# Stick-breaking attention on one core: split scores, a one-pass mask, projection portions around the turning

## What was changed

The projected q and k are no longer kept in float32: ScalarE writes a rounded part (`q_hi`, `k_hi`, float32r) and VectorE the rest (`q_lo`, `k_lo`) by a subtraction from the bank. The scores are three float32r products (hi hi, hi lo, lo hi) in place of one float32 product. The mask and its identity are float32r. A step takes all `stay` sigmoids before its `beta` sigmoids, and the scan waits for the former alone. The 24 matmuls of a projection group are cut anew over three places: ahead of the turning, between its second and third part, and behind it, ahead of `values`. v is kept once and not twice, its turning comes last in step 0, and `stay` lies in unused tiles of `cat`.

```diff
         pieces = raw[:].rearrange("p a k n -> p (a k n)").rearrange("p (j n) -> p j n", n=T)
         with ExitStack() as front:
             w = dict(raw=pieces[:, 0:3].rearrange("p j (k n) -> p j k n", n=P), v=pieces[:, 3],
+                     sb_v=pieces[:, 6].rearrange("p (t n) -> p t n", n=P), sb_wT=pieces[:, 7],
                      q=pieces[:, 4:8:2], k=pieces[:, 5:8:2])
             w["in"] = [sem(f"sbw_in{j}") for j in range(3)]
             w.update((n, sem(f"sb_{n}")) for n in ("hi_done", "lo_done", "projd"))
...
     nc, sb, sem, ps, a, ident = (k[n] for n in ("nc", "sb", "sem", "ps", "a", "ident"))
     w_raw, w_hi, w_lo, w_in_s, hi_done, lo_done, projd = (w[n] for n in ("raw", "hi", "lo", "in", "hi_done", "lo_done", "projd"))
     q_f, k_f, v_f = w["q"], w["k"], w["v"]
-    v = sb("v", [P, 2, NT, P], F32, c)
-    stay = sb("stay", [P, 2, 2, T], F32, c)
+    v, wT = w["sb_v"], (sb("wT0", [P, T], F32, c), w["sb_wT"])
+    stay = cat[:, 4:8, :].rearrange("p (b h) n -> p b h n", b=2)
     beta = sb("beta", [P, 2, 2, T], F32, c)
     prod = sb("prod", [P, 2, T + 1], F32, c)
-    wT = sb("wT", [P, 2, T], F32, c)
-    never = sb("never", [P, P], F32, c)
-    names = "sb_qkv sb_z sb_sig sb_scan sb_w sb_turn sb_copied sb_pv sb_cat sb_one".split()
-    (qkv_done, z_done, sig_done, scan_done, w_done, turned, copied,
-     pv_done, cat_done, one) = (sem(n, c) for n in names)
+    never, eye = (sb(n, [P, P], F32R, c) for n in ("never", "eye"))
+    never_f = wT[0][:, 0:P]
+    q_hi, k_hi, q_lo, k_lo = (sb(n, [P, 2, T], F32R, c) for n in ("q_hi", "k_hi", "q_lo", "k_lo"))
+    names = "sb_qkv sb_lo sb_z sb_stay sb_beta sb_scan sb_w sb_turn sb_copied sb_pv sb_cat sb_one sb_mask".split()
+    (qkv_done, lows_done, z_done, stay_done, beta_done, scan_done, w_done, turned, copied,
+     pv_done, cat_done, one, mask_made) = (sem(n, c) for n in names)
     w_dram = a["w_in"][0].rearrange("(k p) c -> p k c", p=P)
     BANK_TURN, BANK_O, BANK_P = 4, 6, 7
 
...
     z_before = [sum(len(chunks(x)) for x in range(g)) for g in range(STEPS + 1)]
 
 
-    fill = {0: ((0, 12), (12, 24)), 1: ((0, 12), (12, 24)), 2: ((0, 12), None), 3: ((12, 24), None),
-            4: ((0, 12), None), 5: ((12, 24), None), 6: ((0, 12), (12, 24)), 7: ((0, 12), (12, 24))}
+    fill = {0: ((0, 12), None, (12, 24)), 1: (None, None, (0, 24)), 2: ((0, 7), None, (7, 12)),
+            3: ((12, 16), (16, 20), (20, 24)), 4: ((0, 4), (4, 8), (8, 12)), 5: ((12, 16), (16, 20), (20, 24)),
+            6: ((0, 12), (12, 16), (16, 24)), 7: ((0, 12), None, (12, 24))}
     group_at = {0: 0, 1: 1, 2: 2, 3: 2, 4: 3, 5: 3, 6: 4, 7: 5}
     split_at = {0: 4, 2: 5, 6: 6}
 
     def parts(g):
         return [(h, s, min(s + 4, block_of(g) + 1)) for h in range(2) for s in range(0, block_of(g) + 1, 4)]
+
+    def lows(n):
+
+        p, m = divmod(n, 6)
+        return 4 * p + min(m, 4) if p < SB_PAIRS else 4 * SB_PAIRS
 
 
     turns, n = {}, 0
...
         @block.gpsimd
         def _(pool):
             pool.memset(prod[:, :, T:T + 1], 1.0).then_inc(one, 1)
-            pool.memset(never[:], 0.0).then_inc(one, 1)
+            pool.memset(never_f, 0.0).then_inc(one, 1)
             pool.wait_ge(one, 2)
-            pool.affine_select(out=never[:], in_=never[:], compare_op=ALU.is_gt, fill=-1e30, base=0,
+            pool.affine_select(out=never_f, in_=never_f, compare_op=ALU.is_gt, fill=-1e30, base=0,
                                pattern=[[-1, P]], channel_multiplier=1).then_inc(one, 1)
 
         @block.scalar
...
                 src = bank(k, BANK_O + n % 2 if p == 0 else BANK_P)
                 dst = (q_f[:, p % 2], k_f[:, p % 2], v_f[:])[j]
                 scale = DK ** -0.5 if p == SB_PAIRS and j == 0 else 1.0
-                act.activation(dst[:, hf * HALF:(hf + 1) * HALF], src, ACT.Copy, scale=scale).then_inc(qkv_done, 1)
+                if p < SB_PAIRS and j < 2:
+                    dst = (q_hi, k_hi)[j][:, p % 2]
+                dst = dst[:, hf * HALF:(hf + 1) * HALF]
+                act.activation(dst, src, ACT.Copy, scale=scale).then_inc(qkv_done, 1)
 
             def copy_v(p):
                 for m in range(2):
                     r = turns["v", p] + m
                     act.wait_ge(turned, r + 1)
-                    act.activation(v[:, p % 2, 4 * m:4 * m + 4, :].rearrange("p t n -> p (t n)"),
+                    if p:
+                        act.wait_ge(pv_done, NT * p)
+                    act.activation(v[:, 4 * m:4 * m + 4, :].rearrange("p t n -> p (t n)"),
                                    bank(k, BANK_TURN + r % 2), ACT.Copy).then_inc(copied, 1)
 
             def sigmoids(g):
                 b = g % 2
+                if g >= 2:
+                    act.wait_ge(scan_done, 2 * g - 2)
                 for n, (s, e) in enumerate(chunks(g)):
                     c = z_before[g] + n
                     act.wait_ge(z_done, c + 1)
-                    if n == 0 and g >= 2:
-                        act.wait_ge(scan_done, 2 * g - 2)
-                        act.wait_ge(turned, turns[g - 2] + len(parts(g - 2)))
-                    z = ps[:, 2 * (c % 2):2 * (c % 2) + 2, 0:e - s]
-                    act.activation(stay[:, b, :, s:e], z, ACT.Sigmoid, scale=-SCALE).then_inc(sig_done, 1)
-                    act.activation(beta[:, b, :, s:e], z, ACT.Sigmoid, scale=SCALE).then_inc(sig_done, 1)
+                    act.activation(stay[:, b, :, s:e], ps[:, 2 * (c % 2):2 * (c % 2) + 2, 0:e - s], ACT.Sigmoid,
+                                   scale=-SCALE).then_inc(stay_done, 1)
+                if g >= 2:
+                    act.wait_ge(turned, turns[g - 2] + len(parts(g - 2)))
+                for n, (s, e) in enumerate(chunks(g)):
+                    c = z_before[g] + n
+                    act.activation(beta[:, b, :, s:e], ps[:, 2 * (c % 2):2 * (c % 2) + 2, 0:e - s], ACT.Sigmoid,
+                                   scale=SCALE).then_inc(beta_done, 1)
 
             def copy_w(g):
                 for m, (h, s, e) in enumerate(parts(g)):
...
                     act.wait_ge(turned, r + 1)
                     if m == 0 and g >= 1:
                         act.wait_ge(pv_done, g)
-                    act.activation(wT[:, h, s * P:e * P], bank(k, BANK_TURN + r % 2, (e - s) * P), ACT.Copy)\
+                    act.activation(wT[h][:, s * P:e * P], bank(k, BANK_TURN + r % 2, (e - s) * P), ACT.Copy)\
                        .then_inc(copied, 1)
 
             split_hi(0)
             split_hi(1)
+            act.wait_ge(one, 3)
+            act.activation(never[:], never_f, ACT.Copy).then_inc(mask_made, 1)
+            act.activation(eye[:], ident[:], ACT.Copy).then_inc(mask_made, 1)
             evict(0)
             evict(1)
             split_hi(2)
...
 
             def weights(g):
                 b, nk = g % 2, (block_of(g) + 1) * P
-                dve.wait_ge(sig_done, 2 * z_before[g + 1])
+                dve.wait_ge(stay_done, z_before[g + 1])
                 if g >= 1:
                     dve.wait_ge(w_done, g)
                 for h in range(2):
...
                     dve.tensor_tensor_scan(prod[:, h, T - nk:T][:, ::-1], x, x, 1.0, ALU.mult, ALU.bypass)\
                        .then_inc(scan_done, 1)
                 dve.wait_ge(scan_done, 2 * g + 2)
+                dve.wait_ge(beta_done, z_before[g + 1])
                 dve.tensor_tensor(beta[:, b, :, 0:nk], beta[:, b, :, 0:nk], prod[:, :, T + 1 - nk:T + 1],
                                   ALU.mult).then_inc(w_done, 1)
 
...
                 dve.wait_ge(pv_done, g + 1)
                 dve.tensor_copy(cat[:, p, i * P:(i + 1) * P], bank(k, BANK_O, P)).then_inc(cat_done, 1)
 
-            for t in range(4):
-                split_lo(t)
-            dve.wait_ge(one, 3)
+            def evict_lo(n):
+                p, m = divmod(n, 6)
+                j, hf = divmod(m, 2)
+                cols = slice(hf * HALF, (hf + 1) * HALF)
+                dve.wait_ge(qkv_done, n + 1)
+                dve.tensor_tensor((q_lo, k_lo)[j][:, p % 2, cols],
+                                  bank(k, BANK_O + n % 2 if p == 0 else BANK_P),
+                                  (q_hi, k_hi)[j][:, p % 2, cols].bitcast(F32), ALU.subtract).then_inc(lows_done, 1)
+
+            split_lo(0)
+            split_lo(1)
+            evict_lo(0)
+            evict_lo(1)
+            split_lo(2)
+            evict_lo(2)
+            evict_lo(3)
+            split_lo(3)
+            dve.wait_ge(one, 1)
             for g in range(STEPS + 1):
                 p, n = divmod(g, NT)
                 if g < STEPS:
                     weights(g)
                     if n in split_at and 3 * p + split_at[n] < TILES:
                         split_lo(3 * p + split_at[n])
+                if p + 1 < SB_PAIRS and group_at[n] < 4 and 24 in (part[1] for part in fill[n] if part):
+                    evict_lo(6 * (p + 1) + group_at[n])
                 if g >= 1:
                     evict_o(g - 1)
```

(42 more changed lines are left out.)

## The program it belongs to

```python
def stick_breaking_attention(q, k, v):   # 8 heads, 1024 positions, 64 per head
    scale = Dh ** -0.5
    def block(args):                     # one block of 128 queries
        i, q_i = args
        z = jnp.einsum('bhqd,bhkd->bhqk', q_i, k).astype(jnp.float32) * scale
        mask = key_pos[None, :] < q_pos[:, None]
        log_beta = jax.nn.log_sigmoid(z)
        log_one_minus = jnp.where(mask, jax.nn.log_sigmoid(-z), 0.0)
        later = lax.cumsum(log_one_minus, axis=3, reverse=True) - log_one_minus
        weights = jnp.where(mask, jnp.exp(log_beta + later), 0.0)
        return jnp.einsum('bhqk,bhkd->bhqd', weights.astype(v.dtype), v)
```

## Where the time went without the edit

| what | value |
|---|---|
| median of 3 runs | 1363.33 us (1356.03 to 1363.99) |
| the profiled execution: its own time, its span | 1365.12 us, 1363.5 us |
| busy over the span: TensorE, VectorE, ScalarE | 91%, 66%, 54% |
| matmuls of z, first start to last start | 70.4 to 348.3 us |
| 180 to 220 us: TensorE, VectorE, ScalarE busy | 37.03, 18.32, 17.30 us of 40 |
| granted TensorE clock from 100 to 340 us | 1.00 |

### One profiled run, no edit

How to read it: one execution, slowest core, us unless ns; L and a number is a source line. 1 busy time by engine, 2 the same in 40 slices (tenths; PEclk the granted TensorE clock), 3 DMA queues, 4 the chain that set the end, 5 groups by cost and what they waited for, 6 DMA issues and landing times. The chain is left out here.

```text
span 1363.5 us, 17957 instructions
## 1 busy us (share of the span) xinstructions
PE 1235.8 (91%) x6564; PEld 961.5 (71%) x6564; DVE 893.2 (66%) x831; ACT 742.5 (54%) x756; POOL 305.3 (22%) x270
## 2 busy tenths in 40 slices
PE   3999989898899997779965999999999999999975
PEld 2767767676588876568853777777777777777742
DVE  4145464636367329444375988988888988889825
ACT  6154554545353144212142877777877777777723
POOL 0000000000201002010043244444444444444400
PEclk9999999999899997579986999999999999999989
DMA  5210001010111002064317999999999999999847
GB/s 169 62 32 17 20 12 32 16 32 1 47 32 47 1 1 93 31 238 136 96 54 257 386 396 383 382 383 380 382 382 380 382 378 385 382 384 384 299 180 313
DMA packets 85840, 271.61 MB, mean 199 GB/s; under 512 B 14641, under 2 KB 48545, under 8 KB 61217
## 3 DMA queue, kind: packets, MB, share of 16 engines
q1 hardware_dynamic: 75760, 249.89, 49.5%
q0 software_dynamic: 8880, 16.87, 3.8%
q10 hardware_dynamic: 1152, 4.19, 0.8%
HBM read 253.91 MB, written 25.79 MB: 205 GB/s over the span
## 5 line engine op out<-in xcount | busy, mean ns | idle before, releaser
L1840 PE MATMUL ps<-w_high,x_hi 128*128 128x512 f32 x512 | 206.4, 403 | 4.8 <-DVE hid L1766 2.9
L1840 PE MATMUL ps<-w_high,x_lo 128*128 128x512 f32 x512 | 203.6, 398 | 0.0
L1840 PE MATMUL ps<-w_lower,x_hi 128*128 128x512 f32 x512 | 203.4, 397 | 0.0
L1107 POOL DMA_INDIRECT x_g<-h_dram,who x33 | 160.2, 4855 | 40.6 <-POOL who L1103 27.6
L1780 DVE TENSOR_TENSOR d_lo<-cat,d_hi 128x2048 fp32r<-128x2048 f32 x64 | 146.3, 2287 | 25.5 <-ACT d_hi L1701 25.5
L1752 DVE TENSOR_TENSOR w_lower<-w_raw,w_high 128x2048 fp32r<-128x2048 f32 x62 | 141.7, 2285 | 24.8 <-ACT w_high L1680 24.8
L1757 DVE TENSOR_TENSOR w_lower<-w_raw,w_high 128x2048 fp32r<-128x2048 f32 x64 | 143.4, 2279 | 0.0
L422 DVE TENSOR_TENSOR_SCAN prod<-stay 128x256 f32<-128x256 f32 (+7 forms) x64 | 83.4, 1345 | 91.0 <-ACT beta L373 91.0
L1686 ACT ACTIVATE w_high<-w_raw 128x2048 fp32r<-128x2048 f32 x62 | 118.8, 1917 | 25.6 <-PE ps L1840 25.6
L1701 ACT ACTIVATE d_hi<-cat 128x2048 fp32r<-128x2048 f32 x64 | 122.2, 1910 | 16.8 <-PEq L1187 13.3
L1680 ACT ACTIVATE w_high<-w_raw 128x2048 fp32r<-128x2048 f32 x62 | 118.3, 1908 | 0.0
(11 more groups left out here) (263 smaller groups left out, 2315.6 us busy)
## 6 DMA issues: line engine op xcount, KB each, us to landing
w_raw<-exp_w_gate SPq DMA_DIRECT2D x64, 1024.0 KB, 7.4
w_raw<-exp_w_up SPq DMA_DIRECT2D x64, 1024.0 KB, 9.3
cat<-exp_w_down SPq DMA_DIRECT2D x64, 1024.0 KB, 8.3
w_raw<-w_in SPq DMA_DIRECT2D x25, 512.0 KB, 3.8
xt<-x SPq DMA_DIRECT2D x8, 512.0 KB, 7.2
w_raw<-w_out SPq DMA_DIRECT2D x8, 512.0 KB, 5.4
x_g<-x SPq DMA_DIRECT2D x8, 512.0 KB, 3.9
x_dram<-cat SPq DMA_DIRECT2D x8, 512.0 KB, 4.9
```

What stands on the lines that cost most here:

```text
L1107: pool.indirect_dma_start(x_g[0:CAP, j, :], None, k["h2_dram"][:, :], bass.IndirectOffsetOnAxis(ap=who[j][0:CAP, 0:1], axis=0), bounds_che ...
L1840: mm = pe.matmul(out, x_[:, n // 3, :], w_[:, n // 3, :], start=(n == 0), stop=(n == 3 * KD - 1))
```

## Timing with the edit

Change in run time: -1.4%.

The changed kernel takes 1344.2 us (median of 4 runs, 1343.15 to 1345.54) against 1363.66 us of the kernel before (4 runs, 1356.03 to 1364.4). The ratio is 0.9861 with a 95% interval of 0.9836 to 0.9885: faster by 1.4%. The forecast was 1345 us (1330 to 1363).

The account below looks back on a forecast made before the run. The prediction took TensorE to set the pace of the stick-breaking stage. Savings of 6 (scores), 8 (mask) and 12 (waits) less 8 us of added cost gave 18 us, 1363 to 1345 us, range 1330 to 1363.

Parts of the forecast that it names:

- The bound: Stick-breaking stage: TensorE sets the pace, later stages start when it ends, so what is saved should reach the end.
- Scores: Score products: three float32r terms cost about 1.3 us where float32 took 1.7; 6 us less over four pairs.
- the feared case: Score products: the two heads' float32r products do not overlap, some 20 us more, time about 1372 us.
- Mask: Mask in single passes: should halve or better, 0.25 us saved in each of 32 steps, 8 us less.
- Waits on the copies: Turning of the weights: projection portions between and behind it hide most of 18.7 us of TensorE waits, say 12.
- The stall of about a microsecond: Longest steps: ScalarE copies turned parts only after all its sigmoids, so about a microsecond returns; within the 8 us charged.
- The earlier scan: Ahead of the turning: it gains back the weights' 2.9 us of slack, as the turning comes 1.9 us sooner.
- The late turning of v: First projection group: its eviction is delayed, some 1.5 us per pair, within the 8 us charged.

## Review

### Why the prediction held, and which of its terms did not

The main cause of the 19.5 us is where the projection portions stand. The kernel before let TensorE wait 19.7 us for ScalarE's copies of the turned weights; with portions between the parts of the turning and ahead of `values` 4.3 us of that are left. With the portions of steps 2 to 7 alone put back, the kernel took 1358.5 us, 14.3 us over the changed kernel's 1344.2, and the waits were back at 12.1 and 6.6 us. The cheaper scores and mask are the second cause: with both alone back in float32 it took 1350.6 us, 6.4 more. With the two sigmoids of a chunk together again it took 5.5 more, and with v turned early, in three buffers, 8.9 less. 14.3 + 6.4 + 5.5 - 8.9 is 17.3 us. The other 2.2 stay open: they may lie in the noise or in how the parts act on each other, and no run puts `stay` back in tiles of its own.

- The bound. The prediction said that TensorE sets the pace of this stage and that what is saved there reaches the end. It does: the stage fell by 19.0 us and the span by 19.9.
- Scores, forecast 6 us less: 5.0 (37.4 to 32.4). The 6 does not follow from the prices beside it: 1.3 for 1.7 us per seven tiles of keys makes about 8 us over 144 tiles. Those 1.3 us count full-rate matmuls alone; the seven tiles took 1.42, as the first term took 0.34 us in place of 0.23 and the last 0.27 where its 384 columns need 0.17. The two heads' products overlap, so the feared case, in which they run one behind the other and cost some 20 us more, did not come; one term of both heads takes 0.23 us per 512 keys. The Trainium skill, in "TensorEngine Tiling (Array Packing)", Key Properties, says that different tiles of the array load weights and multiply in parallel; the trace agrees, with rows of both heads 0.23 us apart.
- Mask, forecast 8 us less: 5.6 (15.0 to 9.4). "Halve or better" was too much: 0.47 us a step became 0.29.
- Waits on the copies, forecast 12 us less: too little. 15.4 us of the old waits went and 7.7 us of the turning with them, while the projection, with the half-rate matmuls aside, grew by about 4.3 us at the borders of its pieces: some 19 us. The stall of about a microsecond that was feared in the longest steps came: 0.89 us once a pair, in the 4.3 us that are left.
- The earlier scan (all `stay` sigmoids first), said to give back the slack that the earlier turning takes from the weights: it was worth 5.5 us, but for another wait. With the two sigmoids of a chunk together again TensorE waited only 0.4 us for weights at the turning, and 6.1 us (0.3 in the changed kernel) for the bank that `k_lo` is read from, as VectorE makes `k_lo` behind the weights of the longest step.
- The late turning of v, forecast at 1.5 us a pair, or 6 us: with v turned early, in three buffers, the kernel took 1335.3 us, so it costs 8.9. The wait itself was rightly sized (1.91 us in three pairs, 0.44 in the fourth, 6.2 in all). The step that failed is the price of a stall: 16 matmuls behind two of these waits ran at the lower clock, most of them 0.43 us apart and not 0.23, and the prediction had nothing for that. It is 3.1 us more.

So 1345 came out beside 1344.2 by luck, as errors cancelled: the mask and scores were set 3.4 us too high and the late v about 3 us too low, against a hiding of waits set some 7 us too low.

### What to carry to other kernels

When TensorE's waits on another engine's copies are short and many, spread independent work over each gap rather than put it all ahead of the first one; count a cost for each further piece (here about 4.3 us for 28 more pieces). When a piece of work is moved later in one engine's list, look at what stands behind it in the other engines' in-order lists: here a late turning of v held up an eviction, a split and a bank, and the kernel with v turned early, in three buffers, was 8.9 us faster.

### What the runs showed of the hardware

A stall of 1.91 us, in which TensorE waits for the low part of q behind the late turning of v, cost more than itself. In the changed kernel the granted clock was 1.00 before and fell behind that wait in the second and third pair. The table of stretches (from and to, length; busy us and instructions of TensorE, its weight loads, VectorE, ScalarE and GpSimd; then granted clock, DMA share, GB/s):

```profile
79.00:84.00 5.00, 3.25 (x14) 2.73 (x15) 4.97 (x5) 2.61 (x5) 0.00 (x0) 1.00 0.38 105
145.00:150.00 5.00, 3.09 (x12) 2.29 (x11) 4.74 (x6) 3.07 (x6) 0.00 (x0) 0.81 0.39 108
150.00:155.00 5.00, 5.00 (x25) 3.76 (x23) 0.76 (x1) 0.45 (x1) 0.00 (x0) 0.85 0.00 0
213.00:218.00 5.00, 3.09 (x12) 2.31 (x11) 4.71 (x6) 3.09 (x6) 0.00 (x0) 0.84 0.38 105
218.00:223.00 5.00, 5.00 (x25) 3.74 (x23) 0.79 (x1) 0.39 (x1) 0.00 (x0) 0.82 0.00 0
```

Eight matmuls in each of those two places ran wholly or in part at the lower level, 1.2 GHz, and those around them at 2.4. The same wait in the first pair (79 to 84 us) left the clock at 1.00, and with scores and mask in float32 waits of 1.5 us at the same three places did too. The place in the kernel alone does not decide it: with the portions put back to their old places the same three waits of 1.91 us came, and there the clock fell in the first and third pair and not in the second:

```profile
80.00:85.00 5.00, 3.28 (x8) 2.67 (x9) 4.96 (x5) 2.58 (x5) 0.00 (x0) 0.66 0.38 105
152.00:157.00 5.00, 3.52 (x16) 2.94 (x17) 4.97 (x6) 2.35 (x4) 0.00 (x0) 1.00 0.36 105
222.00:227.00 5.00, 3.16 (x9) 2.60 (x10) 4.97 (x6) 2.70 (x5) 0.00 (x0) 0.77 0.37 105
```

Why one such stall is followed by the lower clock and another not stays open. The Trainium skill, in "TensorE: Matmul & The Clock Gate", Part 1, says that the gate passes half or all of the clock's pulses by how busy the engine has been. The two spacings of the trace, 0.43 and 0.23 us, agree with two levels.
